# Letting the state-space scan of a hybrid layer run beside its attention: per-group scan parameters in two small buffers, and PSUM banks divided between the two

## The chip, the cores and the metric

The kernel runs as one program on the 8 cores of one Trainium2 chip. Each core handles four prompt sequences and one sample sequence (two cores share a sample sequence and keep half of its rows each); the cores do not talk to each other. The time is the device time of the slowest core, in microseconds (us). The engines of a core are TensorE (PE), VectorE (DVE), ScalarE (ACT), GpSimd (POOL) and SyncE (SP); DMAs are issued here from SP and from POOL.

## The reference, cut to what matters

Two layers, applied to a prompt pass (4 sequences of 256 tokens) and then to a sample pass (1024 tokens, with 512 cached ones in front). Each layer is: norm, one input projection, four groups of heads side by side, one output projection, norm, MLP. Two of the steps matter here, and they read the same projection and do not read each other:

```python
def attend(q, k, v, scale):                       # used by three of the four groups
    s = jnp.einsum('bqhgd,bkhd->bhgqk', qblk, kf)
    p = jax.nn.softmax(s, axis=-1)
    return jnp.einsum('bhgqk,bkhd->bqhgd', p, vf)

def ssm_scan(u, a_re, a_im, log_dt, b_re, b_im, c_re, c_im, h0):
    bu = jnp.einsum('gpc,btgc->btgp', b_bar, u.astype(jnp.complex64))
    bu = bu.at[:, 0].add(a_bar * h0)
    _, h = lax.associative_scan(_linrec, (a_seq, bu), axis=1)
    y = jnp.einsum('gcp,btgp->btgc', c_mat, h).real
    return y, h[:, -1]

# ssm_mixer: both directions of ssm_scan, then
    g = jax.nn.gelu(y.reshape(b, t, SSM_WIDTH))
    z = g @ p['ssm_w_glu'].astype(F32)
    out = z[..., :SSM_WIDTH] * jax.nn.sigmoid(z[..., SSM_WIDTH:])
# token_mixers: concatenate [o_diff, o_gqa, o_ssm, o_mla], then  @ w_out
```

There are 16 scan groups with 64 complex states each and two directions.

## The kernel before

The program is not written engine by engine. Every operation is entered in a list with the keys that it reads and writes and with a guessed cost (`Sched.add`), and a list scheduler (`Sched.schedule`) then fixes the order of each engine once and for all: of the operations that are ready on an engine in its own clockwork it takes the one that was entered first. On the chip each engine (and SP's DMA queue) goes through its list in that order and waits at each entry for its semaphores. A write waits for the last writer and all readers of its key, so DMAs that write one key go one after the other. `S.alias` makes a key wait for all users of other keys, for memory that is used twice.

A run of a layer (`run_job`) enters: input projection of 8 row tiles, `attention`, `ssm_run`, `out_proj`, a second norm and `mlp`. There are four such runs: prompt layers 0 and 1, sample layers 0 and 1.

**Attention.** For each of 16 "items" (8 for the differential heads, 4 GQA, 4 MLA; per sequence, or per block of 512 queries) it walks the key tiles, one **step** per key tile: a score matmul into a PSUM bank (`mm`, 512 query columns in the sample pass, 256 in the prompt pass), an exponential on ACT into one of two buffers `pT`, and the product with the values (`pv`, L1090: 4 or 2 matmuls of 65 columns). The sample pass has 384 steps per layer (192 differential, 96 GQA, 96 MLA), the prompt pass 128. Scores rotate over PSUM banks 0 to 3, outputs over 6 and 7. After each pair of differential items a square root runs on ACT.

**Scan.** `ssm_run` works on 8-token chunks. Per group it makes: **bu**, 8 matmuls that gather the inputs (weights `rpad`), and an ACT copy of their result; then for each of two directions a **half-step**: two state matmuls (L1193, L1194, called ssw) into a bank; two DVE products with the tables `CC` and `SSs`; a POOL difference; the DVE scan (L1216; four in the prompt pass, one in the sample pass); a matmul with `j2` into a bank; two more DVE products, one of which reads that bank; a POOL sum; and the matmuls with `Mm` and `Qm` into the group's output bank. After both directions come a Gelu on ACT and 8 matmuls (weights `rpad`, L389, called **y**) that put the result into two collecting banks; after groups 7 and 15 ACT copies these out. At the end a small matmul with `w_glu` and a sigmoid finish 8 row tiles.

The scan's parameters (4 matrices of 1 MB and 2 tables of 2 MB) are loaded whole at its start, into memory that attention used (`S.alias([RK], ATT_KEYS)`), so the loads wait for attention's last instruction. Within the scan, banks 0, 1 and two of 4 to 7 rotate for bu, ssw and `j2`, banks 2 and 3 for the group output; there are four buffers of each temporary. `out_proj` loads `w_out` (POOL's queue) into the memory of the scan's parameters, and so waits for the scan's end.

## Time and profile before

| | us |
|---|---|
| median of 2 runs (4525.87 and 4549.49) | 4537.68 |
| the profiled execution | 4470.23 |
| its span on the slowest core, core 7 (the cores lie from 4432.3 to 4469.2) | 4469.2 |
| busy in the span: PE / DVE / ACT / POOL | 2823.8 / 1504.0 / 1441.2 / 1069.7 |

No engine is busy for more than 63% of the span, so the page's totals say little; the stages have different limits. In the profile's table by stretch each row gives, for a stretch in us from the span's start: its length, then the busy time and the number of instructions of PE (matmuls), PEld (weight loads, which overlap with matmuls), DVE, ACT and POOL, then PEclk, the granted clock of TensorE as a share of 2.4 GHz (0.50 is 1.2 GHz), the busy share of the DMA engines and GB/s. In the timeline a row has start, duration, engine, line, operation, out<-in, and in brackets the idle time of the engine before it with what ended it. The chain of waits lists the pieces of the path that ended last: start, duration, engine or DMA.

### The profile page before, as it was taken

To read this page: it belongs to the slowest core of one execution; us is meant where nothing else is said; L and a number is where in the kernel's file an instruction comes from. 1 tells how busy PE (TensorE), PEld (TensorE's weight loads), DVE (VectorE), ACT (ScalarE), POOL (GpSimd) and SP (SyncE) were. 2 spreads that over 40 slices of the span, in tenths; PEclk is the share of its full clock that TensorE was granted. 3 is DMA by queue.
4 is the path that set the end of the run, shared out by engine and by line. 5 is a ranking of instruction groups with operands and counts; after the bars stand their busy time and mean duration, and the time that the engine had idled before them with its cause. 6 is when DMAs were issued, how large, how long until landed. Compare 5 with 4: busy or idle time off the path is not lost.

```text
span 4469.2 us, 57944 instructions; the slowest of 8 cores (4432.3 to 4469.2 us)
## 1 busy us (share of the span) xinstructions
PE 2823.8 (63%) x16898; PEld 1582.7 (35%) x16898; DVE 1504.0 (34%) x4105; ACT 1441.2 (32%) x2924; POOL 1069.7 (24%) x1240
## 2 busy tenths in 40 slices
PE   1332333655579664658925599775994679956696
PEld 0330331323237432323822233342382223334255
DVE  4984982444310243420124511042012531023101
ACT  1110112571231256123023377613302357732220
POOL 1431431001364200236320000024622000012551
PEclk7555556855689885569966755757996755566798
DMA  5126125102274210146350000015523000021542
GB/s 99 33 59 103 36 59 115 36 2 76 40 93 60 62 32 22 56 67 79 48 128 15 5 1 1 31 52 73 75 40 63 1 1 1 1 77 24 76 57 67
DMA packets 223448, 219.44 MB, mean 49 GB/s; under 512 B 25794, under 2 KB 197058, under 8 KB 220068
## 3 DMA queue, kind: packets, MB, share of 16 engines
q0 software_dynamic: 174720, 120.20, 20.1%
q1 hardware_dynamic: 48420, 95.53, 6.7%
q8 instruction: 144, 2.36, 0.2%
q14 instruction: 164, 1.34, 0.1%
HBM read 302.87 MB, written 33.03 MB: 75 GB/s over the span
## 4 chain that ended last, share of the span: by engine, by line
PE 48%; DMA 13%; DVE 12%; issue 11%; ACT 8%; POOL 6%; SPq 1%; DVEq 1%; ACTq 0%; POOLq 0%
PE ps L384 37%; PE ps L1090 6%; POOL hb L345 3%; DVE arena L345 3%; DMA arena<-ssm_scr_b 2%; ACT pT L365 2%; PE ps L396 2%; DMA arena<-mlp_w 2%; DVE tmpf L354 2%; POOL arena L345 2%; ACT L365 2%; PE ps L389 2%; ACT arena L371 2%; POOL x_sb L345 2%; DMA arena<-ssm_d 1%
## 5 line engine op out<-in xcount | busy, mean ns | idle before, releaser
L384 PE MATMUL ps<-arena 128*128 128x256 bf16 (+7 forms) x5376 | 1028.9, 325 | 233.8 <-DVE arena L345 146.2
L365 ACT ACTIVATE pT<-ps 128x512 bf16<-128x512 f32 (+1 forms) x1280 | 693.1, 555 | 532.1 <-PE ps L384 233.7
L384 PEld LDWEIGHTS ps<-arena 128*128 128x128 bf16 (+4 forms) x5376 | 562.6, 109 | 371.7 <-issue 261.9
L345 POOL TENSOR_TENSOR arena<-arena 128x128 f32<-128x128 f32 (+2 forms) x320 | 296.9, 931 | 982.5 <-DVE arena L345 804.3
L384 PE MATMUL ps<-actT,arena 128*128 128x512 bf16 x2048 | 469.8, 391 | 33.0 <-DMA arena<-mlp_w 20.9
L384 PE MATMUL ps<-arena,actT 128*128 128x512 bf16 (+1 forms) x1536 | 393.3, 413 | 100.8 <-DMA arena<-w_out 56.5
L345 DVE TENSOR_TENSOR tmpf<-ps,modb 128x256 f32<-128x256 f32 (+1 forms) x192 | 98.6, 514 | 1041.6 <-PE ps L384 941.5
L1090 PE MATMUL ps<-arena,pT 128*128 128x65 bf16 x3584 | 353.2, 231 | 122.2 <-ACT pT L365 79.8
L1090 PEld LDWEIGHTS ps<-arena,pT 128*128 128x128 bf16 x3584 | 210.9, 115 | 471.9 <-issue 468.0
L396 PE MATMUL ps<-ident,hb 128*128 128x128 bf16 (+2 forms) x832 | 108.5, 278 | 384.7 <-POOL hb L345 354.7
L371 ACT CAST arena<-ps 128x128 bf16<-128x128 f32 x208 | 89.3, 433 | 796.2 <-PE ps L384 457.0
L345 DVE TENSOR_TENSOR arena<-arena 64x1024 f32<-64x1024 f32 (+7 forms) x428 | 332.7, 796 | 24.0 <-POOL arena L345 7.5
L384 PEld LDWEIGHTS ps<-actT,arena 128*128 128x128 bf16 x2048 | 201.5, 100 | 296.5 <-issue 78.9
L345 POOL TENSOR_TENSOR arena<-pT 128x512 bf16<-128x512 bf16 x256 | 266.1, 1042 | 161.3 <-ACT pT L365 156.3
L345 POOL TENSOR_TENSOR x_sb<-x_sb,tmpf 128x256 f32<-128x256 f32 (+1 forms) x192 | 173.6, 904 | 438.4 <-DVE tmpf L345 438.0
L384 PEld LDWEIGHTS ps<-arena,actT 128*128 128x128 bf16 x1536 | 157.6, 107 | 299.1 <-issue 186.9
L365 ACT ACT_TABLE_LOAD x135 | 173.2, 1283 | 193.4 <-DVE stat L351 71.5
L365 ACT ACTIVATE junk<-x_sb 128x1024 bf16<-128x1024 f32 x80 | 84.2, 1053 | 458.0 <-POOL x_sb L345 458.0
L396 PEld LDWEIGHTS ps<-ident,hb 128*128 128x128 bf16 (+2 forms) x832 | 75.8, 130 | 425.5 <-issue 419.0
L345 DVE TENSOR_TENSOR arena<-ps,arena 128x128 f32<-128x128 f32 (+2 forms) x480 | 135.1, 296 | 265.1 <-PE ps L384 105.8
L1094 DVE RECIPROCAL stat<-ps 128x2 f32<-128x2 f32 (+1 forms) x192 | 33.6, 175 | 538.5 <-PE ps L1090 534.8
L345 POOL TENSOR_TENSOR tmpf<-tokf 128x128 f32<-128x128 f32 (+1 forms) x48 | 22.5, 469 | 749.3 <-DVE tokf L354 672.2
(158 smaller groups left out, 2940.3 us busy)
## 6 DMA issues: line engine op xcount, KB each, us to landing
arena<-mlp_w POOLq DMA_DIRECT2D x64, 512.0 KB, 6.2
arena<-mlp_w POOLq DMA_DIRECT2D x16, 2048.0 KB, 20.4
arena<-w_ada POOLq DMA_DIRECT2D x24, 1024.0 KB, 11.8
arena<-ssm_scr_b SPq DMA_DIRECT2D x16, 1024.0 KB, 5.8
arena<-ssm_scr_f SPq DMA_DIRECT2D x8, 2048.0 KB, 9.5
arena<-w_in POOLq DMA_DIRECT2D x4, 3776.0 KB, 29.5
modb<-modscr SPq DMA_DIRECT2D x24, 512.0 KB
ssm_scr_f<-arena SPq DMA_DIRECT2D x16, 512.0 KB, 9.0
```

Source lines behind the costliest of these rows:

```text
L345: return E(eng, lambda h: h.tensor_tensor(out=out, in0=in0, in1=in1, op=op), reads, writes, cost=ecost(eng, fsz(out)))
L354: return E(eng, lambda h: h.scalar_tensor_tensor(out=out, in0=in0, scalar=scalar, in1=in1, op0=op0, op1=op1), reads, writes, cost=ecost(en ...
L365: return E("act", lambda h: h.activation(out=out, in_=in_, func=func, **kw), reads, writes, cost=ecost("act", fsz(out)) + (0.1 if accum_ou ...
L371: return E("act", lambda h: h.copy(out, in_), reads, writes, cost=c)
L384: ins = h.matmul(out, lhsT=l, rhs=r, start=(i == 0), stop=(i == n - 1))
L389: return E("pe", lambda h: h.matmul(out, lhsT=l, rhs=r, start=start, stop=stop, skip_group_check=skip), reads, writes, cost=mmcost(l, r) + ...
L396: ins = h.transpose(o, i_, idn)
L1090: ins = hh.matmul(ops_[:, s_, :], lhsT=pT[pi][:, s_ * 128:(s_ + 1) * 128], rhs=V[:, kt, vh, :], start=(kk == 0 and s_ == 0), stop=(kk == n ...
L1094: E("dve", lambda h_, ops_=ops_: h_.reciprocal(st_(48, 48 + nsub), ops_[:, :, 64]), [pk(bo)], [("st", 48)])
```

## The change

Line numbers of the changed program differ by a few (ssw is L1223 and L1224, `pv` L1095, the helpers L384 and L389 are L385 and L390).

The parameters of the scan are no longer loaded whole. `load_prm(g)` loads those of one group, six DMAs on SP that all write one key, into one of two buffers; group g+1's are asked for at the start of group g. The buffers and all temporaries lie in memory that the input projection's weights free, so the region no longer waits for attention. Attention's scores get banks 0 and 1 alone and its outputs 2 and 3; the scan gets bank 4 alone for bu, ssw and `j2`, bank 5 for the group output, 6 and 7 for collecting. Temporaries go from four buffers to two. The gathered outputs go to `tokb` and `hb`; the sample pass's initial state is staged in `tokf`, a buffer of the differential heads. One column of each table is stored apart in the setup (`ssm_scr_c1`). `w_out` goes to the memory that attention's operands free, so its load waits for attention and no longer for the scan.

```diff
+    ssm_scr_c1 = nc.dram_tensor("ssm_scr_c1", [2, 2, 128, 32], F32)
...
+                S.add("sp", lambda h, blk=blk, which=which: _dma_nc(h, ssm_scr_c1.ap()[l, which, :, blk * 8:(blk + 1) * 8], tabo[:, :, 1]),
+                      [P + "tabo"], [("scr_c1", l)], dma=True, cost=0.15, lat=2.5)
...
+        att_s_rot = Rot([0, 1])
+        att_o_rot = Rot([2, 3])
...
-                    bo = aux_rot.next()
+                    bo = att_o_rot.next()
...
-                        bs = mm_rot.next()
+                        bs = att_s_rot.next()
...
-        S.alias([RK], ATT_KEYS)
...
-        Mm = cv([128, 32, 128], BF16); PSm = cv([128, 32, 128], BF16); PSWm = cv([128, 32, 128], BF16); Qm = cv([128, 32, 128], BF16)
-        CC = cv([128, 32, 128]); SSs = cv([128, 32, 128]); r8 = cv([128, 32])
-        for idx, t_ in enumerate((Mm, PSm, PSWm, Qm)):
-            S.dma("sp", t_.rearrange("p g m -> p (g m)"), ssm_scr_b.ap()[l, idx], reads=[("scr_b", l), RK], writes=[P + "mats"])
...
+        prm = []
+        for i_ in range(2):
+            prm.append(dict(M=cv([128, 2, 128], BF16), PS=cv([128, 2, 128], BF16), PSW=cv([128, 2, 128], BF16),
+                            Q=cv([128, 2, 128], BF16), CC=cv([128, 2, 128]), SS=cv([128, 2, 128])))
...
+        def load_prm(g):
+            gs = g % 2
+            pr = prm[gs]
+            for idx, kk_ in enumerate(("M", "PS", "PSW", "Q")):
+                S.dma("sp", pr[kk_], ssm_scr_b.ap()[l, idx].rearrange("p (d g m) -> p d g m", d=2, g=16)[:, :, g, :],
+                      reads=[("scr_b", l), RK], writes=[(P + "prm", gs)])
+            for idx, kk_ in enumerate(("CC", "SS")):
+                S.dma("sp", pr[kk_], ssm_scr_f.ap()[l, idx].rearrange("p (d g m) -> p d g m", d=2, g=16)[:, :, g, :],
+                      reads=[("scr_f", l), RK], writes=[(P + "prm", gs)])
...
+            ld = tokf[0:32, 0:256].rearrange("p (r q) -> p r q", r=2)
+            LDK = [("tokf", 0)]
...
-        ybanks = {0: (6, 7), 1: (4, 5)}
-        s_rots = {0: Rot([0, 1, 4, 5]), 1: Rot([0, 1, 6, 7])}
-        y_rot = Rot([2, 3])
+        ybanks = {0: (6, 7), 1: (6, 7)}
+        s_rots = {0: Rot([4]), 1: Rot([4])}
+        y_rot = Rot([5])
...
+        load_prm(0)
         for g in range(16):
...
-            ui = g % 4
+            ui = g % 2
...
+            if g + 1 < 16:
+                load_prm(g + 1)
...
-                wi = (g % 2) * 2 + d_
+                wi = d_
...
         for i in range(NT):
-            bz = mm_rot.next()
+            bz = [4, 5][i % 2]
...
-        w_out_sb = carve(16384, [128, 8, 1024], BF16)
-        S.alias(["w_out"], ssm_keys)
+        w_out_sb = carve(30208, [128, 8, 1024], BF16)
+        S.alias(["w_out"], ATT_KEYS)
...
+            S.alias([f"sr{l}{job['name']}_region"], ["w_in", UK] + ATT_KEYS)
             attention(job, l)
```

Since a scheduler sets the order, the diff does not show where the scan's pieces come to stand. Three places:

TensorE, prompt layer 0, the scan once attention's matmuls are through; before, and with the change (`ps` with a number is a PSUM bank; `j2` is the matmul after the scan, `rpad` x8 is bu, L389/L390 into the output bank are the products with M and Q):

```order
L384 MATMUL ps0<-arena,j2 128x128
L384 MATMUL ps4<-arena,j2 128x128
L1193 MATMUL ps0<-arena 128x128
L1194 MATMUL ps0<-arena 128x128
L1193 MATMUL ps4<-arena 128x128
L1194 MATMUL ps4<-arena 128x128
L389 MATMUL ps2<-arena 128x128 x2
L384 MATMUL ps0<-arena,rpad 128x128 x8
L389 MATMUL ps2<-arena 128x128
```

```order
L1223 MATMUL ps4<-arena 128x128
L1224 MATMUL ps4<-arena 128x128
L390 MATMUL ps5<-arena 128x128
L385 MATMUL ps4<-arena,j2 128x128
L1223 MATMUL ps4<-arena 128x128
L1224 MATMUL ps4<-arena 128x128
L390 MATMUL ps5<-arena 128x128 x2
L385 MATMUL ps4<-arena,j2 128x128
L385 MATMUL ps4<-arena,rpad 128x128 x8
L390 MATMUL ps5<-arena 128x128
```

Both directions of a group stood side by side in two banks; now they stand one behind the other, all in bank 4, and 8 matmuls of y (banks 6 and 7) follow before the next group's pair. 20 of the 32 half-steps of a prompt layer and 13 of the 32 of a sample layer stand behind attention's last `pv`; the others stand among its steps.

TensorE, sample layer 0, within attention (score matmuls have 512 columns, `pv` 65); before, and with the change:

```order
L384 MATMUL ps3<-arena 128x512
L1090 MATMUL ps6<-arena,pT0 128x65 x4
L384 MATMUL ps0<-arena 128x512
L1090 MATMUL ps6<-arena,pT1 128x65 x4
L384 MATMUL ps1<-arena 128x512
```

```order
L385 MATMUL ps1<-arena 128x512
L1095 MATMUL ps2<-arena,pT0 128x65 x4
L385 MATMUL ps0<-arena 128x512
L385 MATMUL ps4<-arena,rpad 128x128 x8
L1095 MATMUL ps2<-arena,pT1 128x65 x4
L385 MATMUL ps1<-arena 128x512
L1095 MATMUL ps2<-arena,pT0 128x65 x4
L385 MATMUL ps0<-arena 128x512
L390 MATMUL ps5<-arena 128x128
L1223 MATMUL ps4<-arena 128x128
L1224 MATMUL ps4<-arena 128x128
L1095 MATMUL ps2<-arena,pT1 128x65 x4
```

A score matmul stood four steps ahead of its `pv`, now two. The scan's matmuls stand between a score and a `pv`; the first of them comes after 205 of the 384 steps, since the initial state waits for the last differential item's use of `tokf`; in the prompt pass the first ssw comes after 26 of 128.

SP's queue, prompt layer 0, the scan's loads; before (all of them), and with the change (12 DMAs, two groups, of the many):

```order
L79 DMA arena<-ssm_scr_b 128x4096
L79 DMA arena<-ssm_scr_f 128x4096
L79 DMA arena<-ssm_scr_r 128x32
L79 DMA arena<-ssm_scr_b 128x4096
L79 DMA arena<-ssm_scr_f 128x4096
L79 DMA arena<-ssm_scr_b 128x4096 x2
```

```order
L79 DMA arena<-ssm_scr_b 128x2x128 x4
L79 DMA arena<-ssm_scr_f 128x2x128
L79 DMA arena<-ssm_scr_b 128x2x128
L79 DMA arena<-ssm_scr_f 128x2x128
L79 DMA arena<-ssm_scr_b 128x2x128 x3
L79 DMA arena<-ssm_scr_f 128x2x128 x2
```

Six large loads became 96 small ones. Of the twelve, the first four, the fifth and the seventh are an even group's; the sixth is the first of the odd group that follows, and it may only be issued when that buffer's last user is through; the even group's last table stands behind it.

## Rows read from the trace of the kernel before

**Rows 1.** Table by stretch, prompt layer 0: attention, parameter loads, scan, `w_out` load.
```profile
880.00:1006.00 126.00, 66.65 (x394) 29.90 (x394) 53.92 (x232) 90.58 (x179) 7.96 (x19) 0.50 0.03 5
1006.00:1036.00 30.00, 0.00 (x0) 0.00 (x0) 0.46 (x2) 0.24 (x1) 0.00 (x0) 0.50 0.82 279
1036.00:1151.00 115.00, 83.05 (x441) 51.69 (x442) 62.98 (x321) 18.75 (x36) 29.64 (x64) 0.50 0.02 6
...
1163.00:1180.00 17.00, 0.84 (x9) 0.60 (x10) 0.00 (x0) 2.03 (x3) 0.91 (x1) 0.55 0.75 123
```

**Rows 2.** Table by stretch, sample layer 0: GQA steps, MLA steps, loads, scan.
```profile
2733.00:2826.00 93.00, 90.68 (x521) 35.55 (x520) 8.39 (x29) 64.77 (x109) 0.61 (x1) 0.50 0.01 2
2826.00:2887.00 61.00, 52.07 (x510) 23.65 (x509) 4.87 (x16) 55.60 (x100) 0.00 (x0) 0.95 0.01 1
2887.00:2921.00 34.00, 0.59 (x6) 0.32 (x3) 1.53 (x7) 0.27 (x1) 0.00 (x0) 0.50 0.66 248
2921.00:3018.00 97.00, 78.54 (x432) 52.79 (x432) 54.09 (x193) 13.63 (x33) 30.61 (x64) 0.52 0.02 7
```

**Rows 3.** Chain of waits: the `w_out` loads of prompt and sample layer 0.
```profile
1163.54 16.09 DMA arena<-w_out
...
3036.98 14.06 DMA arena<-w_out
```

**Rows 4.** Timeline: the scan's last pieces, prompt layer 0, then two of sample layer 0.
```profile
1129.15 2.01 PE L384 MATMUL ps<-arena,rpad 128*128 128x128 bf16 x8
...
1137.27 0.31 PE L1194 MATMUL ps<-arena 128*128 128x128 bf16 x1
...
1138.83 0.49 DVE L345 TENSOR_TENSOR arena<-ps,arena 128x128 f32<-128x128 f32 x2
...
1140.41 1.21 DVE L1216 TENSOR_TENSOR_SCAN arena<-arena 128x32 f32<-128x32 f32 x4 [0.49 <-POOL arena L345]
...
1141.77 0.77 PE L384 MATMUL ps<-arena,j 128*128 128x128 f32 x2 [0.83 <-DVE arena L1216]
1142.64 0.29 DVE L345 TENSOR_TENSOR arena<-ps,arena 128x128 f32<-128x128 f32 x1 [0.62 <-PE ps L384]
...
1143.08 0.46 POOL L345 TENSOR_TENSOR arena<-arena 128x128 bf16<-128x128 f32 x1 [2.77 <-DVE arena L345]
...
1143.89 0.27 PE L389 MATMUL ps<-arena 128*128 128x128 bf16 x1 [1.35 <-DVE arena L401]
1144.31 0.28 ACT L365 ACTIVATE arena<-ps 128x128 bf16<-128x128 f32 x1 [4.74 <-PE ps L389]
...
1144.73 1.01 PE L389 MATMUL ps<-arena,rpad 128*128 128x128 bf16 x8 [0.57 <-ACT arena L365]
...
3013.74 0.45 POOL L345 TENSOR_TENSOR arena<-arena 128x128 f32<-128x128 f32 x1 [0.15 <-PE ps L389]
...
3015.20 0.47 DVE L1216 TENSOR_TENSOR_SCAN arena<-arena 128x128 f32<-128x128 f32 x1
```

**Rows 5.** Timeline of SP's queue: three 1 KB DMAs that write one key.
```profile
385.25 4.46 SPq L564 DMA_DIRECT2D arena<-ssm_d  x3
```

**Rows 6.** Timeline, sample layer 0, one GQA step: score, exponential, pv.
```profile
2803.83 0.60 PE L384 MATMUL ps<-arena 64*128 64x512 bf16 x1
2804.05 0.60 ACT L365 ACTIVATE pT<-ps 128x512 bf16<-128x512 f32 x1 [0.33 <-PE ps L1090]
...
2804.37 0.40 PE L1090 MATMUL ps<-arena,pT 128*128 128x65 bf16 x4
```

**Rows 7.** Timeline, prompt layer 0: ACT goes from square root back to exponential.
```profile
924.38 1.28 ACT L365 ACT_TABLE_LOAD   x1
...
925.68 0.66 ACT L365 ACTIVATE pT<-ps 128x256 bf16<-128x256 f32 x2
```

**Rows 8.** Groups by line and shape, 2840 to 2887 us: MLA steps, group 0's bu.
```profile
L365 ACT ACTIVATE pT<-ps 128x512 bf16<-128x512 f32 x78 | 43.4, 597 | 3.7 <-PE ps L1090 1.5 <-ACT pT L365 0.2
...
L384 PE MATMUL ps<-arena,rpad 128*128 128x128 bf16 x8 | 2.0, 406 | 0.0
```

More of the change, by code:

```diff
@@ L828, in _build_program @@
                 [("mqT", t) for t in range(NT)] + [("mkT", t) for t in range(12)] + [("mV", t) for t in range(12)])
-    MIX_KEYS = [("mixed", t) for t in range(NT)]
+    MIX_KEYS = [("mixed", t) for t in range(NT)] + [("mixed_s", t) for t in range(NT)]
     TOKF = [("tokf", k) for k in range(5)]
@@ L1124, in ssm_run, with cv @@
         RK = P + "region"
-        S.alias([RK], ATT_KEYS)
         o_ = [16384]
-        def cv(shape, dt=F32):
+        o2_ = [A_ATT_END + 4096]
+        def cv(shape, dt=F32, tail=False):
             n = 1
@@ L1149, in ssm_run @@
[L1149 to L1165 removed]
+            sz = (n * esz + 3) // 4 * 4
@@ new lines, in ssm_run @@
+        Ug = [cv([128, 128], BF16) for _ in range(2)]
+        Wt = [cv([128, 128]) for _ in range(2)]
+        T1 = [cv([128, 128]) for _ in range(2)]
+        Gt = [cv([128, 128]) for _ in range(2)]
+        Hb = [cv([128, nseq, nch + 1], BF16) for _ in range(4)]
+        Yg = [cv([128, 128], BF16) for _ in range(2)]
+        Hfin = cv([128, nseq, 32], tail=True)
+        g0 = cv([128, 32], tail=True)
+        g0t = cv([128, 32], tail=True)
+        r8 = cv([128, 32], tail=True)
+        c1 = cv([128, 2, 32], tail=True)
@@ new lines, in ssm_run @@
+        h0b = cv([128, 32], BF16, tail=True)
+        ygT = [tokb[:, :], hb[:, :]]
+        YGK = [[("tokb", k) for k in range(4)], HB]
+        sgl = tmpf[:, 0:256]
+        S.dma("sp", r8, ssm_scr_r.ap()[l], reads=[("scr_r", l), RK], writes=[P + "r8"])
+        def load_prm(g):
[7 more added lines that the diff above has]
+                      reads=[("scr_f", l), RK], writes=[(P + "prm", gs)])
@@ new lines, in ssm_run @@
+        if job["past"]:
+            ld = tokf[0:32, 0:256].rearrange("p (r q) -> p r q", r=2)
+            LDK = [("tokf", 0)]
+            S.dma("sp", ld[:, 0, 0:64], h0re_d.ap()[l], writes=LDK)
+            S.dma("sp", ld[:, 0, 64:128], h0im_d.ap()[l], writes=LDK)
+            S.dma("sp", ld[:, 1, 0:64], h0im_d.ap()[l], writes=LDK)
+            S.dma("sp", ld[:, 1, 64:128], h0re_d.ap()[l], writes=LDK)
+            S.dma("sp", c1, ssm_scr_c1.ap()[l].rearrange("w p g -> p w g"), reads=[("scr_c1", l), RK], writes=[P + "c1"])
+            bT_ = 4
+            trs([(psf(bT_)[:, r * 32:(r + 1) * 32], ld[:, r, :], identf[0:32, 0:32]) for r in range(2)],
+                LDK + ["identf", RK], [pk(bT_)])
@@ L1295, in mlp @@
         RK = P + "region"
-        S.alias([RK], ["w_out", "w_in", UK] + MIX_KEYS)
+        S.alias([RK], ["w_out", "w_in", UK] + MIX_KEYS + ATT_KEYS + list(job.get("ssm_keys", [])))
         for jb in range(16):
```

90 lines of the change are left out of this document (39 added, 51 removed).

## The prediction

> **What bounds the kernel now.** I read the table by stretch first, since no engine's total is near the span. In a prompt layer [rows 1] attention takes 126 us; then nothing computes for 30 us while the parameters load; the scan takes 115 us, and 17 us go to a stretch in which `w_out` is awaited. In a sample layer [rows 2] the GQA steps have PE 97% busy (90.68 of 93) at a granted clock of 0.50, which is 1.2 GHz; the MLA steps run at 0.95 (nearly 2.4 GHz) and are held by ACT (55.60 of 61); the loads take 34 us, the scan 97. The chain of waits confirms that the `w_out` loads are on the path, 16.09 and 14.06 us [rows 3]. The timeline of one group [rows 4] gives every link of the scan, that of one GQA step [rows 6] the links of attention's loop.
>
> **What goes.** The loads no longer wait for attention: 30 us per prompt layer, 34 per sample layer. `w_out` loads beside the scan: 16 and 14. So 46 and 48 us per layer, hidden by a scan tail that is longer than any of these loads; without that tail they would return whole.
>
> **The tail behind attention.** Bank 4 makes the scan serial. A half-step by [rows 4]: ssw 0.31, hop 0.10, two products 0.49, hop 0.15, POOL difference 0.45, hop 0.10, four scans 1.21, hop 0.15 (end 1141.62 to 1141.77), `j2` 0.77, hop 0.10 (1142.54 to 1142.64), product 0.29, hop 0.15 (1142.93 to 1143.08), after which the bank is free: 4.27. With the sample's one scan of 0.47 it is 3.53. A group has two, less the last hop of 0.15, then bu 0.15 + 2.01, then Q's start to Gelu 0.42, Gelu to y 0.42 (both from start times), y 1.01, which stands ahead of the next ssw: 8.39 + 4.01 = 12.4 us, sample 10.9. The products with M and Q and the POOL sum lie beside bu.
>
> To this comes SP. Six DMAs that write one key go one after the other; three of 1 KB took 4.46 us, so (4.46 − 0.33)/2 = 2.07 each, the 0.33 being my allowance for what follows the last [rows 5]. At the 279 GB/s of [rows 1], 64 and 128 KB add 0.23 and 0.47: some 2.4 us, an estimate, 14.4 for six. From one buffer's release (Q's start) to its next need is a group and the 1.85 of Gelu and y: 14.2 prompt, 12.8 sample, and one or two of the even group's loads stand on SP behind the odd group's first. I charge 0.7 per group in the prompt, 1.9 in the sample: 13.1 and 12.8. Bounds: nothing, where 2.07 holds (12.4 a group), and 18 us for six at 3.0 each.
>
> Prompt: 10 groups are left behind attention: 131 against 115, **+16**. Sample: 6 groups and a half-step with a Gelu and y: 6 × 12.8 + 7.5 = 84 against 97, **−13**.
>
> **Attention gets longer.** What lies there now delays it where PE or ACT is the bound.
>
> *ACT.* Each Gelu needs two table loads. A load took 1.28 us and the next activation began 0.02 after it [rows 7]: 1.28 + 0.28 + 1.28 = 2.84 per Gelu. Five in a prompt layer and six copies of bu (0.28 by the Gelu's shape): 16. Nine in a sample layer: 26. A stop of ACT stops the loop, since there are two `pT`; I count them whole (bounds: nothing, where they fall into ACT's idle 28 of 93 us [rows 2]; or so much). The Trainium skill (ScalarE: Activation LUTs, What ACT_TABLE_LOAD costs) speaks against this change more strongly: it puts a switch of set at about 2.66 us, a load of about 1.28 and a drain of about 1.38. The trace agrees on the load, and the 0.02 behind it shows no drain. By the page the 28 Gelus would cost an estimated 76 us more (28 × 2 × 1.36) and the sum be near 4668, by the row it is the one below.
>
> *PE.* A group costs PE 83.05/16 = 5.2 us (prompt), 78.54/16 = 4.9 (sample). Prompt: 6 × 5.2 = 31, of which half fits into PE's idle 59 of 126 us: +16 (bounds 0 and 31). Sample: 9.5 groups, about half in the GQA steps, where PE is full: +22; in the MLA part bu kept its 2.0 us at the full clock [rows 8], but PE has 9 idle us there: +10 (bounds for both: 10 and 47).
>
> *Score lead.* Two banks make a loop over two steps: pv 0.40 (its last part under the score, 0.33 to the score's start), score 0.60, hop 0.15, exponential 0.60, hop 0.14: 1.82 to 1.89, against 2 × 0.89 (521 matmuls / 5 = 104 steps in 93 us [rows 2]; lengths from [rows 6]). On 288 differential and GQA steps that is 6 to 16, I take **+11**; MLA, where 78 exponentials of 0.60 fill 47 us [rows 8]: pv and score halved, 1.39/2 = 0.70, so +0.1 × 96 = **+10**.
>
> *DVE and POOL.* Their scan pieces (3.9 us of DVE a group, 63/16) share queues with attention's; I charge the prompt, whose DVE is 53.9 us busy there, **+7**, the sample nothing (bounds 0 and 24).
>
> Prompt: 16 + 16 + 7 = +39. Sample: 26 + 32 + 21 = +79. The 16 stores of `ssm_scr_c1` in the setup and the other staging I put at nothing: they lie apart on SP's queue while setup computes; were each awaited, 16 × 2.07 = 33.
>
> **Sum.** Prompt layer −46 + 16 + 39 = +9; sample layer −48 − 13 + 79 = +18. Two of each: +54 on the profiled execution's 4470.23, which is 4524. The median of the runs lies 67 above that execution, so the forecast for a median is **4592 us**, +1.2%. What a measurement of this kernel can tell from no change is about 2%, here 91 us (4447 to 4628).
>
> **Rivals.**
> 1. *Slower: MLA loses its clock.* The MLA steps have 0.95, while the GQA steps, with PE 97% busy, and the scan, 81% busy, had 0.50 and 0.52 [rows 2]; before MLA's rise PE had been all but gapless. With ACT stopped for 2.8 us by each Gelu and PE waiting, the rise may fail. Then 96 steps at 0.93 are 89 instead of 61 + 10, and the scan's PE work 22 instead of 10: +30 per sample layer, 4592 + 60 = **4652**. It decides once MLA runs at 0.50 in both sample layers. Against: the scan's matmuls fill some of PE's gaps.
> 2. *Faster: the gaps absorb the scan.* ACT's idle time takes the Gelus and PE's the matmuls wherever PE isn't full: prompt attention +10, sample +33 (the 11 of the lead and the 22 of the GQA steps). Prompt 10 − 30 = −20, sample 33 − 61 = −28: two of each −96 from 4538: **4442**. For: PE idles 59 of 126 us. Against: orders fixed beforehand, in which a `pv` stands behind whatever the scan's chain makes late.
> 3. *Slower: the small loads set the pace.* At 3.0 us each six take 18, and a group, less the 1.85 of its lead, 16.1: prompt 10 × (16.1 − 13.1) = +30, sample 6 × (16.1 − 12.8) = +20, both twice: **4692**. For: pieces of 128 elements instead of 4096 (the shapes in the order of SP's queue). Against: 2.07 measured [rows 5]. The Trainium skill (DMA: Bandwidth & Descriptors, Rules for kernel authors) asks to join transfers under 64 KB, as mostly overhead; by that this rival would hold.
> 4. *The overlap does not happen*, all 16 groups behind attention: prompt 16 × 13.1 − 115 − 46 = +48.6, sample 16 × 12.8 − 97 − 48 = +60: +217, 4755. Against: the order puts 12 and 19 half-steps inside.
> 5. *A switch of table costs a second 1.28 us* of emptying ACT, which the row does not show because ACT was idle then: 28 Gelus × 2 × 1.28 = +72, **4664**. Against: the next activation began 0.02 later [rows 7]. The drain is the rule of the Trainium skill (ScalarE: Activation LUTs) given above.
>
> **Chances.** Forecast 0.40, the others in turn 0.28, 0.19, 0.08, 0.02, 0.03. The forecast's own range is 4550 to 4650 (0.01 faster, 0.30 same, 0.09 slower); rival 1 spreads over 4610 to 4690 (0.09 same, 0.19 slower); rival 2 sits at the bound (0.12 faster, 0.07 same); rivals 3 and 4 are slower (0.10), 5 mostly (0.01 and 0.02 same). Together: faster 0.13, same 0.48, slower 0.39. A low end of 4450 leaves out half of rival 2, a high end of 4690 the upper part of rivals 1, 3 and 4.
>
> **What the profile would show.** Right: no load stretch of 30 or 34 us and no `w_out` on the chain; behind the last pv a tail of about 131 us (84 in a sample layer) with groups 13 us apart and PE under half busy, its chain going PE, DVE, POOL, DVE, PE through one bank; prompt attention near 165, the sample's some 80 longer than before; some 56 more table loads. MLA's granted clock decides between forecast (0.95) and rival 1 (0.50); waits of ssw for SP's DMAs above 2 us a group speak for rival 3; exponentials that follow one another unbroken beside the scan's matmuls for rival 2. I am wrong if the tail's groups come under 10 us apart (the chain is not serial), or if attention grows by under 20 us.

## The result, and the profile after

The changed kernel takes 4610.57 us (median of 11 runs) against 4493.91 (median of 10) of the kernel before in the same rounds. Some executions run some per cent slower at a lower granted clock, so the ratios compare the other executions alone: 1.031, 95% interval 1.026 to 1.037, where the quotient of the two medians is 1.026. The forecast was +1.2% (4592 us, range 4450 to 4690), most likely within 2%. The time lies in the range, the direction is right, but the loss is well over twice the forecast's and past the 2% line. A second set of rounds gave 1.029 (1.027 to 1.031).

The page by stretch of the changed kernel, core 5 (columns as in the rows before); prompt layer 0 from the first pv to the last and from there to the gates (the matmuls with `w_glu`), then the sample's GQA steps, MLA steps and tail:

```profile
898.00:1056.00 158.00, 95.14 (x546) 48.22 (x546) 71.60 (x352) 106.99 (x202) 18.48 (x42) 0.50 0.11 27
1056.00:1213.00 157.00, 59.39 (x290) 34.48 (x291) 47.09 (x205) 15.93 (x26) 19.61 (x42) 0.50 0.22 49
...
2836.00:2951.00 115.00, 104.58 (x594) 48.30 (x594) 23.77 (x84) 71.87 (x116) 8.33 (x18) 0.50 0.07 16
2951.00:3045.00 94.00, 72.94 (x619) 39.94 (x618) 21.04 (x72) 72.73 (x115) 8.64 (x19) 0.81 0.11 28
3046.00:3147.00 101.00, 39.25 (x197) 23.07 (x194) 25.70 (x85) 8.84 (x17) 14.45 (x29) 0.50 0.26 58
```

Against [rows 1] prompt attention went from 126 to 158 us, and the 30 of loads and 115 of scan became a tail of 157. Against [rows 2] the GQA steps went from 93 (a stretch cut a little wide; their own matmuls span 85) to 115, the MLA steps from 61 to 94 with the granted clock at 0.81 instead of 0.95, and loads and scan together from 131 to 101. The stretch of PE work behind attention is thin: 59 us busy of 157.

Measured from the timelines in the same way for every kernel (first pv, last pv, first gate, first MLP matmul; us, the two layers of each pass):

| | attention | last pv to gates | gates | to the MLP |
|---|---|---|---|---|
| before, prompt | 125.2, 127.6 | 144.9, 143.8 | 7.4, 7.2 | 85.3, 81.9 |
| changed, prompt | 158.2, 159.1 | 157.0, 156.3 | 10.0, 9.7 | 71.2, 70.4 |
| before, sample | 325.4, 324.8 | 137.7, 139.1 | 7.2, 8.0 | 82.4, 82.3 |
| changed, sample | 402.7, 401.8 | 101.3, 103.8 | 9.7, 9.5 | 69.3, 67.3 |

So a prompt layer lost 32 in attention and 12 behind it and got 12 to 14 back from `w_out`; a sample layer lost 77 and got 36 and 13 to 15 back.

What ended the waits of the prompt tail, in the chain of waits of the changed kernel (start, duration, what):

```profile
1047.74 2.57 DMA arena<-ssm_scr_b
1050.38 3.58 DMA arena<-ssm_scr_b
1054.01 3.73 DMA arena<-ssm_scr_b
1057.81 9.63 DMA arena<-ssm_scr_f
1067.50 5.28 DMA arena<-ssm_scr_f
1072.78 0.14 issue
1072.91 0.26 PE ps L1223
...
1097.56 2.54 DMA arena<-ssm_scr_f
...
1124.71 2.45 DMA arena<-ssm_scr_f
```

The reader should see two things. Every second group ends with one load of some 2.5 us on the chain: that is the even group's last table, behind the odd group's first load on SP. And the row in front of the tail's first group is not 2.5 us a piece but up to 9.63. The timeline of the same place tells why (engine, line, out<-in, in brackets PE's idle time and what ended it):

```profile
1056.39 0.97 POOL L79 DMA_DIRECT2D arena<-w_out  x1 [3.92 <-DVE arena L346]
...
1057.81 0.52 SPq L79 DMA_DIRECT2D arena<-ssm_scr_f  x1
...
1067.50 0.52 SPq L79 DMA_DIRECT2D arena<-ssm_scr_f  x1
...
1072.91 0.26 PE L1223 MATMUL ps<-arena 128*128 128x128 bf16 x1 [11.63 <-DMA arena<-ssm_scr_f]
```

`w_out`, 2 MB, is now asked for as soon as attention's last pv is through, and shares the DMA engines with just those small loads for which the first tail group waits. From Gelu to Gelu that group took 24.4 us, the following ones 12.9, 14.4, 12.6, 14.5 and so on; in the sample pass 22.9, then 10.3, 15.7, 10.6, 15.6, 10.1.

### The profile page after: what moved, and what is told of

Read it like the earlier page. It is cut to its first block, busy times and chain, and to the rows that moved or that the text cites. A ratio compares the mean times of both kernels' runs of the same rounds, so it can differ in the third digit from the quotient of the medians.

```text
span 4595.6 us, 58849 instructions; the slowest of 8 cores (4578.4 to 4595.6 us)
## 1 busy us (share of the span) xinstructions
PE 2836.9 (62%) x16898; PEld 1584.6 (34%) x16898; DVE 1508.7 (33%) x4105; ACT 1513.6 (33%) x2976; POOL 1066.7 (23%) x1240
## 4 chain that ended last, share of the span: by engine, by line
PE 49%; DVE 12%; issue 12%; DMA 11%; ACT 8%; POOL 6%; DVEq 1%; SPq 0%; ACTq 0%; POOLq 0%
PE ps L385 39%; PE ps L1095 6%; DVE arena L346 3%; ACT L366 3%; POOL hb L346 3%; PE ps L397 2%; POOL arena L346 2%; ACT pT L366 2%; DVE tmpf L355 2%; DMA arena<-ssm_scr_f 2%; POOL x_sb L346 1%; DMA arena<-ssm_scr_b 1%; DMA arena<-ssm_d 1%; PE ps L390 1%; DVE arena L1247 1%
## 5 line engine op out<-in xcount | busy, mean ns | idle before, releaser
L385 PE MATMUL ps<-arena 128*128 128x256 bf16 (+7 forms) x5376 | 1043.5, 328 | 226.8 <-DVE arena L346 145.8
L385 PEld LDWEIGHTS ps<-arena 128*128 128x128 bf16 (+4 forms) x5376 | 564.5, 110 | 362.0 <-issue 252.7
L346 POOL TENSOR_TENSOR arena<-arena 128x128 f32<-128x128 f32 (+1 forms) x320 | 294.2, 919 | 1248.2 <-DVE arena L346 1095.1
L385 PE MATMUL ps<-actT,arena 128*128 128x512 bf16 x2048 | 470.7, 393 | 25.7 <-DMA arena<-mlp_w 14.5
L1095 PE MATMUL ps<-arena,pT 128*128 128x65 bf16 x3584 | 356.3, 233 | 150.0 <-ACT pT L366 126.8
L385 PE MATMUL ps<-arena,actT 128*128 128x512 bf16 (+1 forms) x1536 | 387.5, 406 | 46.0 <-DVE stat L420 20.0
L1095 PEld LDWEIGHTS ps<-arena,pT 128*128 128x128 bf16 x3584 | 233.4, 118 | 462.1 <-issue 448.0
L372 ACT CAST arena<-ps 128x128 bf16<-128x128 f32 x192 | 50.5, 266 | 836.7 <-PE ps L385 422.9
L385 PEld LDWEIGHTS ps<-actT,arena 128*128 128x128 bf16 x2048 | 203.7, 100 | 287.6 <-issue 69.3
L346 DVE TENSOR_TENSOR arena<-ps,arena 128x128 f32<-128x128 f32 (+1 forms) x448 | 129.7, 290 | 462.9 <-PE ps L390 186.6
L385 PEld LDWEIGHTS ps<-arena,actT 128*128 128x128 bf16 x1536 | 154.0, 105 | 235.4 <-issue 122.8
L346 POOL TENSOR_TENSOR hb<-tmpf,modb 128x1024 bf16<-128x1024 f32 x64 | 149.8, 2341 | 131.7 <-DVE tmpf L355 122.1
L385 PE MATMUL ps<-arena,j 128*128 128x128 f32 x256 | 91.5, 458 | 142.0 <-DVE arena L1247 141.7
```

The costliest lines, as they stand in the source:

```text
L346: return E(eng, lambda h: h.tensor_tensor(out=out, in0=in0, in1=in1, op=op), reads, writes, cost=ecost(eng, fsz(out)))
L372: return E("act", lambda h: h.copy(out, in_), reads, writes, cost=c)
L385: ins = h.matmul(out, lhsT=l, rhs=r, start=(i == 0), stop=(i == n - 1))
L1095: ins = hh.matmul(ops_[:, s_, :], lhsT=pT[pi][:, s_ * 128:(s_ + 1) * 128], rhs=V[:, kt, vh, :], start=(kk == 0 and s_ == 0), stop=(kk == n ...
```

## The experiments

Every ratio is against the kernel before, run in the same rounds.

**1. `w_out` later** (ratio 1.019, interval 1.016 to 1.023)

```diff
+            if g == 14:
+                S.alias(["w_out"], ATT_KEYS)
+                S.dma("pool", ...w_out..., reads=[(P + "Yg", ui)], writes=["w_out"])
```

> The changed kernel, with one thing moved: w_out is no longer asked for at attention's end but behind the Gelu of group 14, when the last group's parameters are nearly in. Theory A (the w_out load that now starts at attention's last pv shares the DMA engines with the small loads of the first tail group, and these, in a row, become 4 to 10 us long each): the gap of PE in front of the first tail group (11.6 us in prompt layer 0 of the changed kernel) falls to some 2 us, about 10 to 14 us less in each of the four layers, 40 to 55 us in all, near 4560 us. Theory B (the row of six loads on one key alone makes that gap, w_out is beside it): within 10 us of the changed kernel, about 4600.

The same kernel's first wait of a tail group for its parameters, and the next one:

```profile
1053.07 0.27 PE L1223 MATMUL ps<-arena 128*128 128x128 bf16 x1 [0.44 <-DMA arena<-ssm_scr_f]
...
1080.33 0.27 PE L1223 MATMUL ps<-arena 128*128 128x128 bf16 x1 [1.54 <-DMA arena<-ssm_scr_f]
```

The 11.63 us in front of the first tail group are 0.44; that group takes 13.2 instead of 24.4, in the sample 15.8 instead of 22.9, and the groups behind it keep their 12.6 and 14.5. The kernel falls from 1.029 to 1.019, some 44 us. Theory A holds. Between the two profiled executions, which lie 37 us apart, the tails got 4 to 8 us shorter, 26 in all; it is not more since `w_out` now runs beside the last groups (15.1 instead of 12.9; in the sample 17.9 instead of 15.6). Most of the other 11 is an earlier first pv (889 instead of 897 us), which run 3 shows to be chance.

**2. A key for each of the six loads** (0.997, 0.994 to 0.999)

```diff
-      reads=[("scr_b", l), RK], writes=[(P + "prm", gs)])
+      reads=[("scr_b", l), RK], writes=[(P + "prm", gs, kk_)])
```

> The changed kernel, with a key of its own for each of a group's six parameter loads, so that they are issued one behind the other without awaiting each other. Theory A (collision with w_out): the first tail group still waits, since the bytes still share the engines, but less, as the waits are not added up: 5 to 8 us less per layer; and the 2.5 us (prompt) to 5 us (sample) by which every second tail group waits for its last table goes: 5 x 2.5 = 12 per prompt layer, 3 x 5 = 15 per sample layer. In all 55 to 85 us, near 4540. Theory B (the row of loads is all of it): the same groups, but the whole of the 11 to 15 us goes too: 95 to 115 us, near 4505. Theory C (the serial chain through bank 4 alone sets the tail): below 20 us.

From 1.029 to 0.997, some 146 us: more than any theory said. In the timeline `w_out` still starts at attention's end, and nobody waits for it:

```profile
1043.27 0.97 POOL L79 DMA_DIRECT2D arena<-w_out  x1 [0.90 <-PE ps L390]
...
1050.48 0.27 PE L1223 MATMUL ps<-arena 128*128 128x128 bf16 x1 [0.89 <-ACT arena L372]
...
1062.27 0.26 PE L1223 MATMUL ps<-arena 128*128 128x128 bf16 x1 [0.50 <-ACT arena L366]
```

PE now waits for ACT's copy or Gelu, not for a load. Groups come 11.9 us apart (prompt) and 10.5 (sample), without the alternation. That is the chain through bank 4 alone, for which the forecast had 12.4 and 10.9. The rest of the surprise is the planner: it counts the loads' times too, and without the row of six, 16 half-steps instead of 12 begin among the prompt's attention steps, at nearly the same length of attention (160 us instead of 158). By 6 us for each of the four that is 24 per prompt layer, 48 of the 146; what is left, 98, is what Theory B said. The small loads are no faster beside `w_out` than in the changed kernel: the two tables issued in the 6 us from its start took 11.7 us (issues: count, KB each, median us to landing):

```profile
arena<-ssm_scr_f SPq DMA_DIRECT2D x2, 128.0 KB, 11.7
```

But they wait side by side, and the group that needs them begins some 15 us after their issue (ssw at 1062.27). So in the changed kernel the collision with `w_out` costs time because loads in a row add up their delays; run 9 shows what happens where the groups are shorter.

**3. Without the stores of `ssm_scr_c1`** (1.023, 1.020 to 1.026) and **the changed kernel again** (1.029, 1.027 to 1.031)

```diff
-                S.add("sp", ...ssm_scr_c1.ap()[l, which, :, blk * 8:(blk + 1) * 8], tabo[:, :, 1]...)
...
-            S.dma("sp", c1, ssm_scr_c1.ap()[l]...)
+            for w_ in range(2):
+                S.add("sp", ...c1[:, w_, :], ssm_scr_f.ap()[l, w_]...[:, :, 1]...)
```

> The changed kernel without the 16 stores of ssm_scr_c1 in the setup; the sample pass takes the column from ssm_scr_f with 4-byte pieces instead, while attention runs. Theory A (the stores of 1024 pieces of 4 bytes hold up the stores of the tables and the loads behind them on SP's queue, which the setup waits for): the first pv comes 12 to 20 us earlier, and the time falls by as much, near 4593. Theory B (the setup differs by chance, between executions): the first pv where it is now, 897 us, and the time unchanged within 5 us.

> The changed kernel once more, unchanged, for the comparison with the kernels of this study: ratio 1.031. Its setup tells what the 16 stores of ssm_scr_c1 cost: theory A (they delay the setup) has the first pv near 897 us again, theory B (chance) between 880 and 890.

The first pv came at 881.4 us without the stores, at 885.0 in the unchanged repetition and at 897.5 in the first profile; runs 1 and 2, which have the stores, had 889.0 and 882.5. So the late setup of the first profile was chance. The two ratios still lie 0.6% apart, outside each other's intervals, and no stage shows it steadily (the largest difference, 13.5 us, is in the MLP stretch ahead of sample layer 0, which lies anywhere between 541 and 556 us in these kernels). Whether the stores cost anything up to these 28 us stays open.

**4. The bank split alone, on the kernel before** (1.016, 1.013 to 1.020)

```diff
+        att_s_rot = Rot([0, 1])
+        att_o_rot = Rot([2, 3])
```

> The kernel before, with one part of the change alone: attention's scores rotate over banks 0 and 1 and its outputs over 2 and 3; the scan is as it was. Theory A (two score banks make a loop of score, exponential and pv over two steps): the differential steps of a sample layer go from 197 to some 204 us as in the changed kernel, the GQA steps by 2 to 4, the MLA steps by 6 to 10; prompt attention by 0 to 4 per layer. In all 30 to 50 us, ratio 1.007 to 1.011. Rival (the lead doesn't matter; the differential steps are longer because SP's loads and staging disturb them): ratio 1.000, within 10 us.

Table by stretch, sample layer 0, differential, GQA and MLA steps:

```profile
2548.00:2752.00 204.00, 172.84 (x969) 67.20 (x968) 32.79 (x105) 143.25 (x231) 5.91 (x10) 0.50 0.02 3
2753.00:2842.00 89.00, 85.47 (x481) 33.11 (x480) 7.78 (x27) 60.01 (x100) 0.61 (x1) 0.50 0.01 1
2842.00:2922.00 80.00, 72.14 (x476) 28.73 (x475) 4.86 (x16) 56.68 (x95) 0.00 (x0) 0.50 0.00 1
```

Counted from the first score matmul, the differential steps grew from 198 to 205 us, as expected; the GQA steps grew from 85 to 89, but the MLA steps, from their first pv to the last, from 57 to 82: their clock stays at 0.50, where it was 0.95 [rows 2]. Nothing of the scan is there yet. With the old banks PE had been busy for 97% of the GQA steps before the clock rose; here it is 96% and then 90%, with a short gap in each turn of the two-bank loop, and the clock does not rise. Sample attention is 39 us longer (364.2 and 365.1), prompt attention 8 (134.1). That is 94 us in the four layers, and 71 in the medians, about half of the whole change's loss, from two lines; in the profile the setup and the MLP stretches, which the edit leaves alone, are 27 us shorter than before.

**5. Relu for the scan's Gelu** (1.020, 1.015 to 1.026)

```diff
-            actf(Yg[ui], psf(by)[:, 0:NC_], AF.Gelu_apprx_tanh, ...)
+            actf(Yg[ui], psf(by)[:, 0:NC_], AF.Relu, ...)
```

> The changed kernel with Relu in place of the scan's Gelu (the output is another; Relu lies in the exponential's table set), so that no table is loaded back and forth within attention. The bank split alone made prompt attention 8 us and sample attention 39 us longer, so 24 and 38 us are left for the scan's own work there. Theory A (each Gelu's two table loads stop ACT and attention's loop for 2.56 us): 5 x 2.56 = 13 us less in each prompt attention, 9 x 2.56 = 23 less in each sample attention, 70 us in all. Rival (the scan's matmuls on PE, up to 31 and 47 us of busy time, are what lengthens attention; ACT has idle time for the loads): below 25 us in all. The tail's groups, where no exponential runs, should stay at 12.6 and 14.5 us.

Prompt attention fell from 158 to 146.3 and 146.4, sample attention from 402 to 379.4 and 380.1. In the prompt that is 12.2/5 = 2.4 us per Gelu, against 2 x 1.28 = 2.56: Theory A. In the sample it is 22.6 for eight Gelus and not nine (the ninth comes after the last exponential, and ACT need not go back): 2.8 each. This mean hides two values: the GQA steps gave 2.1 us per Gelu, at a clock of 0.50 in both kernels, and the MLA steps 3.4, where the clock rose as well. The tail kept its 12.6 and 14.6. The ratio fell by 0.009, some 40 us, less than the 70 of the four attentions: the profiled execution (4528 us) is the lowest of those that the ratio compares, which go up to 4578. The page's row of table loads (count | busy us, mean ns | idle before, what ended it), first of the changed kernel:

```profile
L366 ACT ACT_TABLE_LOAD x187 | 239.9, 1283 | 220.4 <-DVE stat L352 86.9
```

and then of this one:

```profile
L366 ACT ACT_TABLE_LOAD x131 | 168.1, 1283 | 214.9 <-DVE stat L352 84.9
```

52 more loads than the 135 of the kernel before; 56 fewer with Relu. One Gelu among the MLA steps of the changed kernel, in the timeline (ACT, then PE's wait):

```profile
2965.05 1.09 ACT L366 ACTIVATE pT<-ps 128x512 bf16<-128x512 f32 x2 [0.43 <-PE ps L390]
2966.16 1.28 ACT L366 ACT_TABLE_LOAD   x1
2967.45 0.28 ACT L366 ACTIVATE arena<-ps 128x128 bf16<-128x128 f32 x1
2967.75 1.28 ACT L366 ACT_TABLE_LOAD   x1
2969.05 1.09 ACT L366 ACTIVATE pT<-ps 128x512 bf16<-128x512 f32 x2
...
2969.79 0.28 PE L1095 MATMUL ps<-arena,pT 128*128 128x65 bf16 x4 [1.64 <-ACT pT L366]
```

and the changed kernel by stretch, from before the clock's first rise to behind this Gelu:

```profile
2953.00:2957.00 4.00, 3.99 (x29) 2.20 (x27) 0.10 (x1) 2.86 (x5) 0.00 (x0) 0.52 0.14 35
2957.00:2970.00 13.00, 8.34 (x87) 4.66 (x85) 4.13 (x14) 10.32 (x17) 1.82 (x4) 1.00 0.10 26
2971.00:2974.00 3.00, 2.98 (x24) 1.49 (x23) 0.00 (x0) 2.02 (x4) 0.00 (x0) 0.51 0.19 42
```

The 0.81 of the MLA steps is thus a mean of stretches at full clock and at half. Each of the four Gelus among them (at 2967, 2986, 3005 and 3024 us) is followed by a stretch at half clock (2971 to 2974, 2988 to 2994, 3009 to 3014, 3026 to 3031); one more, 3036 to 3041, has no Gelu in front of it. Without these loads the mean is 0.91; GQA and MLA steps of the kernel with Relu, by stretch:

```profile
2803.00:2911.00 108.00, 105.00 (x599) 48.95 (x598) 23.80 (x84) 62.35 (x110) 8.34 (x18) 0.50 0.07 17
2911.00:2990.00 79.00, 66.11 (x619) 36.09 (x618) 21.14 (x72) 61.77 (x107) 8.65 (x19) 0.91 0.13 34
```

**6. Attention's banks for the tail** (0.969, 0.966 to 0.972), on top of run 2

```diff
+        t_rot, ty_rot, G0 = Rot([4, 0, 1, 3]), Rot([5, 2]), 8 if job["caches_out"] else 9
...
+            s_rot = t_rot if g >= G0 else s_rots[ch]
+            by = (ty_rot if g >= G0 else y_rot).next()
```

> The kernel with a key for each parameter load, and beside it: from the first group behind attention (8 in the prompt, 9 in the sample pass) the scan also uses attention's banks, 0, 1 and 3 with 4 for its states, 2 with 5 for its output. Theory A (behind attention the chain of two half-steps through one bank sets the 11.9 and 10.5 us per group): groups fall to 7 to 8 us in the prompt (6.2 in the kernel before, which has four buffers of the temporaries instead of two), 6 to 7 in the sample: 8 x 4.4 = 35 less per prompt layer, 7 x 4 = 28 per sample layer, 126 in all, 4330 us, ratio 0.968. Rival (the loads, even side by side, need 6 x 2 us for a group, or the two buffers of temporaries keep the directions in a row): groups stay above 10 us and less than 50 us are gained.

Table by stretch of this kernel, the tail of prompt layer 0 and that of sample layer 0:

```profile
1049.00:1118.00 69.00, 44.83 (x237) 27.90 (x237) 35.61 (x174) 14.63 (x22) 16.45 (x35) 0.50 0.42 93
2856.00:2912.00 56.00, 35.04 (x199) 23.46 (x198) 24.21 (x87) 9.31 (x17) 14.14 (x29) 0.53 0.47 96
```

The tails fell from 109 to 69 us and from 79 to 55; groups come 4.3 and 8 us apart in turn, 5.5 in the sample. Theory A, on the forecast 0.968. The single bank cost 4 to 6 us a group, and only where nothing else needed the banks. With 6.0 us on average the prompt's groups are as fast as in the kernel before (6.2), so the two buffers of temporaries instead of four cost nothing here.

**7. The initial state staged elsewhere** (0.997, 0.995 to 0.998), on top of run 2

```diff
-            ld = tokf[0:32, 0:256].rearrange("p (r q) -> p r q", r=2)
-            LDK = [("tokf", 0)]
+            ld = carve(LDO, [128, 2, 128], F32)[0:32]
+            LDK = [(P + "Wt", 0), (P + "Wt", 1)]
```

> The kernel with a key for each parameter load, and beside it: the sample's initial state is staged in the scan's own temporaries instead of tokf, so that its scan no longer waits for the last differential item; by the order all 32 half-steps then stand among attention's steps. Theory A (a half-step inside attention costs about (402 - 365)/18 = 2 us, behind it 5.3 us): sample attention grows by 14 x 2 = 28 us, to 431, the tail of 79 goes but for some 5: 46 us less per sample layer, 92 in all, 4365, ratio 0.976. Rival (in the differential steps, where PE has idle time but ACT goes to square root and back and a pv stands behind the chain, a half-step costs as much as behind attention): no gain, 4457.

A miss: the rival was right. All 32 half-steps stand inside attention, the tail is gone, and the time is that of run 2. Table by stretch, differential, GQA and MLA steps of sample layer 0:

```profile
2523.00:2785.00 262.00, 213.97 (x1222) 99.29 (x1220) 62.41 (x217) 171.08 (x266) 21.88 (x45) 0.50 0.10 23
2785.00:2904.00 119.00, 107.77 (x616) 50.93 (x615) 23.19 (x82) 73.88 (x119) 8.78 (x19) 0.50 0.09 22
2904.00:3014.00 110.00, 75.18 (x601) 37.55 (x600) 18.41 (x57) 94.40 (x136) 5.77 (x12) 0.72 0.06 13
```

The differential steps went from 205 to 262 us for 18 half-steps and their Gelus, MLA from 94 to 110 with the gates and Gelus among them. Attention grew by 76 for 13 more half-steps, 5.8 each; behind attention they had cost 79/13 = 6.1. From the first pv to the first MLP matmul a sample layer takes 560 us in both kernels.

**8. Three score banks** on the kernel before (1.013, 1.006 to 1.020)

```diff
+        att_s_rot = Rot([0, 1, 2])
+        att_o_rot = Rot([3])
```

> The kernel before, with attention's scores on banks 0 to 2 and its outputs on bank 3 alone; nothing else. Theory A (what costs 40 us per sample layer with two score banks is the lead of two steps, which leaves PE gaps and so keeps the MLA steps at a granted clock of 0.50): with three, MLA is back at 0.9 or more and near 56 to 62 us instead of 80, the differential steps near 198 instead of 204; ratio 1.000 to 1.006. Rival (any split that takes a bank away keeps the clock down): MLA stays at 0.50 and 80 us, ratio 1.01 to 1.02.

Table by stretch, GQA and MLA steps of sample layer 0:

```profile
2782.00:2870.00 88.00, 80.69 (x471) 31.68 (x471) 7.84 (x27) 58.27 (x99) 0.61 (x1) 0.50 0.01 1
2871.00:2934.00 63.00, 50.92 (x475) 24.54 (x475) 4.86 (x16) 52.77 (x96) 0.00 (x0) 0.87 0.01 1
```

The clock of the MLA steps (second row) is back at 0.87 (0.78 in the second layer) and the MLA steps at 63 us: the lead, not the split as such, held it down. Sample attention is 343 and 345 us, between the old banks' 325 and the split's 364. The ratio is a miss: prompt attention went to 148 us, longer than with two score banks (134). PE's waits in the first prompt attention say where (us in total, times, longest), the score matmuls' waits for ACT first with two score banks (run 4), then with three:

```profile
PE ps L384 <- ACT pT L365: 23.4, 19, 2.3
```

```profile
PE ps L384 <- ACT pT L365: 68.2, 65, 2.8
```

PE's waits for DVE, which reads the output bank, are as before (14.5 and 15.0 us, 4 times each). Now two scores, two exponentials and two pv take turns. Whether the planner chose this order because of the one output bank, no run took apart.

**9. Three parts together** (0.956, 0.950 to 0.963), on top of run 6: groups 0 to 7 share one Gelu, `w_out` behind group 12, four score banks in the sample's differential steps

```diff
+            if ch == 0:
+                cp("dve", carve(g * 2048 + 1024, [128, 128], F32), psf(by)[:, 0:NC_], ...)
+                if gl == 7:
+                    actf(junk..., pre, AF.Gelu_apprx_tanh, ...)
...
+                if g == 12:
+                    S.dma("pool", ...w_out..., reads=[(P + "Yg", ui)], writes=["w_out"])
...
+                        bs = (att_d_rot if kind == "d" and past else att_s_rot).next()
```

> The kernel with a key for each load and attention's banks for the tail's groups (0.969 of the kernel before), and three more parts, each with its own stage. (1) The outputs of groups 0 to 7 are put aside by DVE and go through one Gelu of 1024 columns behind group 7, instead of eight: if each Gelu within attention costs 2.56 us of table loads, as the run with Relu showed (12 and 23 us per layer), prompt attention falls from 160 to some 148, sample attention by some 18. (2) w_out is asked for behind group 12's Gelu: the first tail group (12.0 and 14.3 us) falls to 8 or 9, 4 to 6 us per layer. (3) The sample's differential scores, beside which no scan runs, rotate over four banks: 204 back to 198 us per layer. In all 2 x (12 + 4) + 2 x (18 + 5 + 6) = 90 us, 4252 us against 4342, ratio 0.949. Rival (PE's 24 us of scan work per layer, not the table loads, bounds attention once the loads run in a row): 40 us, 0.96.

Parts 1 and 3 went as expected or better: prompt attention 160 to 141, sample 402 to 374, of it the differential steps 206 to 200 (from the first score). A part of this is that fewer half-steps now begin among the steps, 15 instead of 16 and 17 instead of 19. The MLA steps alone fell from 92 to 74, their clock now at 0.96 (0.90 in the second layer; by stretch):

```profile
2741.00:2815.00 74.00, 59.10 (x593) 31.89 (x592) 15.17 (x52) 59.02 (x101) 4.99 (x11) 0.96 0.09 23
```

Part 2 failed. The small loads met `w_out` again, this time those of the last group; in the chain of waits of this kernel:

```profile
1071.97 15.50 DMA arena<-ssm_scr_b
```

A load of 64 KB took 15.5 us, though it has a key of its own, and group 15 came 24 us behind group 14 (20 in the second prompt layer, 18 and 15 in the sample). In run 2 a group of 11.9 us hid such a delay; the groups here come 4 to 8 us apart.

**10. The same with three score banks and one output bank** (0.970, 0.961 to 0.980)

> The same as the run before it in this group, with three score banks (0 to 2) and one output bank (3) for the GQA and MLA steps and all prompt steps. Theory A (the lead of two steps costs MLA its clock and 40 us per sample layer): the GQA and MLA steps together fall by 10 to 20 us per sample layer, prompt attention by some 6: 30 to 50 us less, ratio near 0.94. Rival (with one output bank each of the 32 items' first pv waits for DVE's two reads of the item before, some 0.8 us): the gain is eaten, 0 to +20 us.

The edit is that of run 8. Prompt attention went from 141 to 173 us. Sample attention went from 374 to 366, the GQA and MLA steps together from 184 to 169 as Theory A said, but 18 instead of 15 half-steps now stand behind it, and the way from the last pv to the gates grew from 65 to 84. The outcome is the rival's, and worse than it said; that its wait for DVE is the reason is not shown (run 8).

**11. `w_out` behind group 14** (0.947, 0.937 to 0.957), otherwise as run 9

> The best of this study (a key for each load, attention's banks for the tail's groups, one Gelu for groups 0 to 7, four score banks in the sample's differential steps) with w_out asked for behind group 14's Gelu instead of group 12's. There it shared the DMA engines with the last group's six loads (one of 64 KB took 15.5 us) and group 15 came 20 to 24 us (prompt) and 15 to 18 us (sample) behind group 14. Theory A (the small loads suffer wherever w_out meets them; behind group 14's Gelu the last of them is in): group 15 comes 6 us behind group 14, 16 less per prompt layer and 11 per sample layer, 54 in all, 4226 us, ratio 0.944, and w_out's own 16 us are hidden by group 15 and the gates behind it. Rival (w_out then comes too late for the output projection): the stretch from the gates to the MLP grows by 5 to 10 us, ratio 0.952.

Table by stretch of this kernel: attention and tail of prompt layer 0, tail of sample layer 0:

```profile
890.00:1031.00 141.00, 98.41 (x546) 48.94 (x547) 77.75 (x390) 93.56 (x189) 21.14 (x48) 0.50 0.17 41
1031.00:1101.00 70.00, 47.97 (x296) 31.74 (x298) 36.83 (x177) 15.84 (x22) 16.88 (x36) 0.55 0.41 89
2797.00:2852.00 55.00, 38.87 (x217) 25.06 (x214) 28.24 (x95) 14.86 (x20) 14.94 (x32) 0.52 0.45 101
```

Group 15 comes 6.7 and 7.8 us (prompt) and 5.9 us (sample) behind group 14, the way to the MLP grew by 1 to 2. 4235.69 us is the best kernel of the study: 5.3% below the kernel before and 8% below the changed one. Against [rows 1], prompt attention and scan together take 211 us instead of 271, and PE is busy for 146 of them.

## Why the prediction came out as it did

The mechanism was right in outline: loads and `w_out` hidden, a serial tail, a longer attention, a net loss. The loss was mis-sized, +54 forecast, some +126 in the profiled executions. That 4592 lies so near to 4610.57 is luck: 67 of it stand for the distance between a median and the profiled execution, taken from two runs that lay high. Over all runs the distance is 24 us before and 14 after, and for the profiled execution 4524 was forecast where 4597 came. Step by step:

- **What goes.** Forecast 46 and 48 us per layer. The loads' gap is gone; `w_out` gave 12 to 15 instead of 14 and 16. But the gain was priced as if the load could start at attention's end for nothing. That is the failed sentence: "hidden by a scan tail". The tail's first group waited for the same DMA engines, and took 24.4 instead of 13.5 (prompt) and 22.9 instead of some 13 (sample); over the four layers it is 9 to 13 us. Run 1 takes 7 to 11 of this away. The change moves `w_out` into the time of SP's small loads, and the forecast priced each alone.
- **The tail per group.** Forecast 13.1 and 12.8, measured 13.5 and 12.5 (the alternation 12.6 and 14.5, 10.3 and 15.7). The chain alone was forecast at 12.4 and 10.9, and run 2 shows 11.9 and 10.5. The loads took 2.2 and 2.4 us (the page's medians to landing), as estimated; rival 3's 3.0 was wrong.
- **The tail as a whole.** Forecast 131 and 84, measured 157 and 101. For the prompt: 11 are the collision, 4 the size of a group (10 x 0.4), and 11 are edges that the sum left out: 4 us from the last pv to the first Gelu, and 7 from the last Gelu to the gates (y and ACT's copies), which the 115 us of the scan before did include. The sample's 17 are the same two, 10 of collision and the edges. From the last pv to the gates a prompt layer lost 12 where 14 were to be won, and a sample layer won 36 instead of 47: this term is the one that was mis-sized, 2 x 26 + 2 x 11 = 74 us.
- **Attention.** Forecast +39 and +79, measured +32 and +77; but the parts were wrong in both directions. The split was put at 0 and 21 and costs 8 and 39 (run 4), because it took MLA's clock; the Gelus were put at 16 with the copies and 26 (for nine, where eight stand among the steps) and cost 12 and 23 (run 5, of the 23 some clock); the scan's matmuls, DVE and POOL were put at 23 and 32 and have 12 and 15 left, by subtraction: no run took these apart, and the parts act on each other through the clock. A right sum over wrong parts is luck. (The four layers together: 17 us less than forecast.)
- **Rival 1**, MLA without its clock, had a true effect and half of the cause. The clock was 0.81 in the changed kernel, between the two values. What the rival named is there: a stretch at half clock follows each Gelu, and the mean is 0.91 with Relu and 0.96 with one Gelu for eight groups. What the prediction had not named is the loop over two score banks, which kept the clock at 0.50 by itself (run 4). With the scan beside it the clock rose: in the 4 us before, PE was busy for 3.99, with the scan's matmuls between scores and pv, where PE in run 4's MLA steps (90% busy) has its gaps. That these matmuls brought it back up is read from the rows; no run changes them alone.
- **Rival 2** fell: attention absorbed little. **Rival 4** fell by the order. **Rival 5**, a second 1.28 us for each switch, fell: in the timeline shown with run 5 ACT is busy up to 0.02 us before each load and again 0.01 to 0.02 behind it, and a Gelu cost the prompt 2.4 us. By the Trainium skill (ScalarE: Activation LUTs, What ACT_TABLE_LOAD costs) two switches of 2.66 us would make an estimated 5.3 per Gelu; the measurement decides.
- **Small loads.** The rule of the Trainium skill (DMA: Bandwidth & Descriptors, Rules for kernel authors) to join small transfers, under 64 KB above all, did not decide: these are of 64 and 128 KB, and side by side the same 96 loads of a layer ran in time (run 2). What cost was that they were in a row, and, where groups are short, that they met `w_out` (run 9).
- **The setup and the gates.** Nothing was charged. The gates became 2 to 3 us longer per layer (9.7 against 7.4). The stores of `ssm_scr_c1` were put at zero, with 33 as the bound; run 3's 0.6% leaves that open. So 74 − 17 + 6 (`w_out`) + 9 (gates) = 72, and 54 + 72 = 126. This closes only because the later first pv (897 against 881 us) and the MLP stretches (17 us shorter in all) happen to cancel in the two profiles.

## What to carry to other kernels

Overlap moves resources as well as work: before dividing PSUM banks, look what the loop that loses them does to PE's gaps and so to its clock, and give the banks back in the stretch where the other side is through. Six small transfers that share one dependence key are one slow transfer, and one large transfer that a change lets start earlier lands on whatever is then on the path. And a phase that switches the activation table belongs in one batch, not in eight.
